# Casts of the residual stream moved from VectorE to ScalarE, and one ring of two buffers for both kinds of gate functions

## The edit

The cast of the stream to bf16 is taken out of VectorE's program and put at the end of a tick of ScalarE's; in the plan it comes two ticks after its "out" piece instead of one. The buffers SIG (for "g") and SIGE (for "gate") become two buffers that "g" and "gate" pieces take in turn, in the order in which they are placed. In the plan a "gate" no longer has to come two ticks after the "pin" of the gate before; a "g" or a "gate" has to come one tick after the second-last user of the ring (its "pin", if that user is a gate). On ScalarE a sigmoid into the ring waits for that same user: for VectorE's product of a "g", for GpSimd's addition of a "gate".

```diff
@@ tick_plan
         elif k == "cast":
-            lo = after(("out", b, x[2]), 1)
+            lo = after(("out", b, x[2]), 2)
         elif k == "gate":
             lo = max(lo, after(("cast", b, 7), 1))
-            if x[2]:
-                lo = max(lo, after(("pin", b, x[2] - 1), 2))
-            elif b:
-                lo = max(lo, after(("pin", b - 1, 7), 2))
...
+        if k in ("g", "gate") and len(sig_users) >= 2:
+            y = sig_users[-2]
+            lo = max(lo, after(y, 1) if y[0] == "g" else after(("pin",) + y[1:], 1))
         return lo
...
+        if x[0] in ("g", "gate"):
+            sig_users.append(x)
@@ program
-    SIG, SIGE = SI[:, 0:512], SI[:, 512:1024]
...
+    sig_users = [x for x in items if x[0] in ("g", "gate")]
+    sig_of = {x: SI[:, (i % 2) * 512:(i % 2 + 1) * 512] for i, x in enumerate(sig_users)}
+    sig_before = dict(zip(sig_users[2:], sig_users))
@@ scalar_program
+        def gate_buffer_free(x):
+            if x in sig_before:
+                y = sig_before[x]
+                act.wait_ge(*at("sg_made" if y[0] == "g" else "bh_ple", *y[1:]))
...
                     act.wait_ge(*at("bgate_acc", b, d))
-                    if last_gate:
-                        act.wait_ge(*at("bh_ple", *last_gate))
-                    act.activation(out=SIGE, in_=PS[bank_of[x]][:, :], func=AF.Sigmoid).then_inc(*done("bsig_made", b, d))
-                    last_gate = (b, d)
+                    gate_buffer_free(x)
+                    act.activation(out=sig_of[x], in_=PS[bank_of[x]][:, :], func=AF.Sigmoid).then_inc(*done("bsig_made", b, d))
...
+                elif x[0] == "cast":
+                    b, d = x[1], x[2]
+                    act.wait_ge(*at("bh_out", b, d))
+                    act.copy(out=HTB[:, b % 2, d, :], in_=H3[:, d, group(b) * 512:(group(b) + 1) * 512]) \
+                        .then_inc(*done("bcast_made", b, d))
@@ vector_program
-                if x[0] == "cast":
-                    b, d = x[1], x[2]
-                    dve.wait_ge(*at("bh_out", b, d))
-                    dve.tensor_copy(out=HTB[:, b % 2, d, :], in_=H3[:, d, group(b) * 512:(group(b) + 1) * 512]) \
-                        .then_inc(*done("bcast_made", b, d))
-                elif x[0] == "hn":
+                if x[0] == "hn":
                     normalise(x[1], x[2])
```

More of the change, by code:

```diff
@@ L232, in tick_plan @@
     n_item = [0]
+    sig_users = []
     never = 10 ** 9
@@ L893, in scalar_program @@
                     norm_bit(x)
-        last_g = None
-        last_gate = None
+        def gate_buffer_free(x):
+            if x in sig_before:
+                y = sig_before[x]
+                act.wait_ge(*at("sg_made" if y[0] == "g" else "bh_ple", *y[1:]))
         def keep(u):
@@ L938, in scalar_program @@
                     act.wait_ge(*at("g_acc", b, hd))
[L939 to L942, removed]
+                    gate_buffer_free(x)
+                    act.activation(out=sig_of[x], in_=PS[bank_of[x]][:, :], func=AF.Sigmoid).then_inc(*done("gsig_made", b, hd))
                 elif k == "gate":
@@ L1158, in vector_program @@
                         dve.wait_ge(*at("og_made", (m - 3) // 8, (m - 3) % 8))
-                    dve.tensor_tensor(out=SG[m % 3], in0=SIG, in1=PS[bank_of[x]][:, :], op=ALU.mult) \
+                    dve.tensor_tensor(out=SG[m % 3], in0=sig_of[x], in1=PS[bank_of[x]][:, :], op=ALU.mult) \
                         .then_inc(*done("sg_made", b, hd))
@@ L1164, in vector_program @@
                     dve.wait_ge(*at("bpin_acc", b, d))
-                    dve.tensor_tensor(out=SIGE, in0=SIGE, in1=PS[bank_of[x]][:, :], op=ALU.mult) \
+                    dve.tensor_tensor(out=sig_of[("gate", b, d)], in0=sig_of[("gate", b, d)], in1=PS[bank_of[x]][:, :],
+                                      op=ALU.mult) \
                         .then_inc(*done("bmul_made", b, d))
@@ L1327, in gpsimd_program @@
                     pool.wait_ge(*at("bmul_made", b, d))
-                    pool.tensor_tensor(out=hv, in0=hv, in1=SIGE, op=ALU.add).then_inc(*done("bh_ple", b, d))
+                    pool.tensor_tensor(out=hv, in0=hv, in1=sig_of[("gate", b, d)], op=ALU.add).then_inc(*done("bh_ple", b, d))
                 elif x[0] == "ms":
```

## The computation

```python
def stick_breaking(q, k, v):          # block of 128 queries
    z = jnp.einsum('bthd,bshd->bhts', qb, kb) * scale
    log_beta = jnp.where(causal, jax.nn.log_sigmoid(z), -jnp.inf)
    log_1m = jnp.where(causal, jax.nn.log_sigmoid(-z), 0.0)
    suffix = lax.cumsum(log_1m, axis=3, reverse=True) - log_1m
    a = jnp.exp(log_beta + suffix)
    ...                               # out = a @ v

for i in range(DEPTH):
    hn = rmsnorm(h, norm_g[i])
    ...
        q, gate = jnp.split(hn @ b_w_in[j], 2, axis=-1)
        o = stick_breaking(q, k_sh, v_sh).reshape(B, S, B_WIDTH)
        mix = (o * jax.nn.silu(gate)) @ b_w_out[j]
    h = h + mix
    h = h + jax.nn.sigmoid(h @ ple_gate_w[i]) * (p[i] @ ple_w[i])
return rmsnorm(h, final_g)
```

## The kernel as it stood

| | |
|---|---|
| time of the runs (median) | 2629.19 us |
| the profiled execution: time, span of its slowest core | 2629.28 us, 2628.2 us |
| span of the 8 cores | 2618.0 to 2628.2 us |
| mean granted TensorE clock of the cores (share of full speed) | 0.949 to 0.956 |
| busy over the span: PE, DVE, ACT, POOL | 84%, 63%, 41%, 46% |
| busy from 1400 to 1730 us (attention): PE, DVE, ACT, POOL | 257.89, 260.50, 204.87, 256.63 of 330 us |
| busy from 2540 to 2628 us (end and tail): PE, DVE, ACT, POOL | 44.23, 40.24, 17.81, 39.53 of 88 us |

### Its profile

One profiled execution on the slowest core, in us unless ns is written; L12 is line 12 of the kernel. 1 busy time (PEld: TensorE's weight loads), 2 busy tenths in 40 slices (PEclk: granted clock), 3 DMA queues, 4 the chain that ended last, 5 costly groups with the idle time before them and its releaser, 6 DMA issues.

```text
span 2628.2 us, 43545 instructions; the slowest of 8 cores (2618.0 to 2628.2 us)
## 1 busy us (share of the span) xinstructions
PE 2214.1 (84%) x11636; PEld 1051.2 (40%) x11636; DVE 1654.7 (63%) x2236; ACT 1080.5 (41%) x1978; POOL 1211.6 (46%) x1896
## 2 busy tenths in 40 slices
PE   0899999999999999999967778787877778788774
PEld 0344444444444444444433334343333334343331
DVE  0377456845575457643278877866677778877553
ACT  1233033302331134113266656655366566555341
POOL 2132002201220022003287878776577877777564
PEclk9999999999999999999989899899999899899987
DMA  7244454445444444444411134353722414435554
GB/s 177 44 69 72 64 83 79 66 74 91 68 70 80 73 73 73 74 74 70 74 30 29 19 48 66 53 82 61 109 45 36 61 27 62 63 61 81 97 110 96
DMA packets 62104, 183.02 MB, mean 70 GB/s; under 512 B 6832, under 2 KB 9136, under 8 KB 61872
## 3 DMA queue, kind: packets, MB, share of 16 engines
q0 software_dynamic: 52080, 162.22, 39.4%
q1 hardware_dynamic: 9792, 18.02, 2.3%
HBM read 334.03 MB, written 8.39 MB: 130 GB/s over the span
## 4 chain that ended last, share of the span: by engine, by line
PE 59%; POOL 15%; issue 10%; DVE 9%; ACT 4%; DMA 1%; POOLq 0%; DVEq 0%; SPq 0%; ACTq 0%
POOL MISC L1307 9%; PE ps L588 8%; PE ps L641 8%; PE ps L618 7%; PE ps L624 7%; PE ps L761 6%; PE ps L654 4%; POOL SQQ L1234 4%; PE ps L771 3%; DVE BP L1121 3%; PE ps L781 3%; PE ps L724 2%; PE ps L710 1%; PE ps L740 1%; PE ps L691 1%
## 5 line engine op out<-in xcount | busy, mean ns | idle before, releaser
L1307 POOL TENSOR_TENSOR MISC<-BP 128x512 bf16<-128x512 f32 (+3 forms) x640 | 596.2, 935 | 169.4 <-DVE BP L1117 54.2
L1207 POOL DMA_DIRECT2D RING<-wts x336 | 186.9, 557 | 907.3 <-PE ps L641 223.5
L1121 DVE TENSOR_TENSOR_SCAN BP<-ps,BP,CST 128x512 f32<-128x512 f32 x384 | 474.1, 1269 | 75.4 <-POOL BP L1311 37.4
L904 ACT ACTIVATE ps<-ps 128x512 f32<-128x512 f32 (+3 forms) x640 | 329.6, 525 | 148.1 <-PE ps L710 145.8
L710 PE MATMUL ps<-XK,MISC 128*128 128x512 bf16 (+3 forms) x640 | 234.8, 370 | 114.0 <-DVE BP L1121 74.9
L724 PE MATMUL ps<-CST,MISC 128*128 128x128 bf16 x2176 | 240.2, 229 | 95.4 <-POOL MISC L1307 92.8
L1234 POOL TENSOR_TENSOR SQQ<-SQQ 128x512 f32<-128x512 f32 x168 | 220.2, 1311 | 194.2 <-ACT SQQ L836 193.8
L919 ACT COPY HTO<-ps 128x1024 bf16<-128x1024 bf16 (+1 forms) x320 | 271.8, 849 | 10.5 <-PE ps L724 9.9
L761 PE MATMUL ps<-HTA,RING 128*128 128x512 bf16 x1024 | 256.0, 398 | 15.0 <-ACT SI L948 10.8
L724 PEld LDWEIGHTS ps<-CST,MISC 128*128 128x128 bf16 x2176 | 162.9, 101 | 245.4 <-issue 188.0
L641 PE MATMUL ps<-XK,RING 128*128 128x512 bf16 x1024 | 229.7, 387 | 11.6 <-DVE XK L1058 11.6
(11 more groups left out here) (91 smaller groups left out, 3277.1 us busy)
## 6 DMA issues: line engine op xcount, KB each, us to landing
RING<-wts POOLq DMA_DIRECT2D x240, 512.0 KB, 5.2
RING<-wts POOLq DMA_DIRECT2D x96, 320.0 KB, 4.5
H<-x SPq DMA_DIRECT2D x32, 256.0 KB, 13.1
y<-H SPq DMA_DIRECT2D x32, 256.0 KB, 5.2
SQQ<-pT POOLq DMA_DIRECT2D x4, 512.0 KB, 8.8
WP<-pT POOLq DMA_DIRECT2D x8, 256.0 KB, 7.5
HTO<-bs SPq DMA_DIRECT2D x2, 512.0 KB, 13.6
WP<-wst POOLq DMA_DIRECT2D x2, 256.0 KB, 15.6
```

The costliest lines, as they stand in the source:

```text
L904: act.activation(out=z, in_=z, func=AF.Sigmoid, scale=-float(SCALE)).then_inc(*done("sn_made", u))
L1121: dve.tensor_tensor_scan(out=P3[:, ii, 1:513], data0=PS[u % 3][:, :], data1=MASK, initial=P3[:, ii, 0:1], op0=ALU.mult, op1=ALU.bypass) \
L1307: pool.tensor_tensor(out=AA[u % 3][:, c0:], in0=P3[:, ii, c0:512], in1=P3[:, ii, c0 + 1:513], op=ALU.subtract).then_inc(*done("a_made", u))
```

## Timing with the edit

New time over old: 1.0041, so close to no change.

The kernel after took 2640.60 us (median of 5 runs), against 2630.24 us for the kernel before beside it: ratio 1.0041, 95% interval 1.0021 to 1.006, some 10.8 us slower. A gain or loss in microseconds is such a ratio times 2629.2 us.

A forecast was written before the change was run, and what follows sets the result against it. Attention stretch: no single engine bounds (PE, DVE, POOL each about 78% busy), so in-loop latency counts; tail gates: one buffer. Gains 6 + 15 + 2 = 23 us, 20 kept: 2609 us, range 2591 to 2627 us.

The forecast's parts named there:

- The second buffer would take most of ScalarE's 76.4 us of waits: Attention stretch: a second buffer removes most of ScalarE's 76.4 us waiting for GpSimd's addition; a fifth counted, 15 us gained.
- 3 of its 23 us: Whole kernel: gains sum to 23 us, 20 kept, because the plan deals pieces out by pace, not by readiness.
- The cast would gain 2 us: Attention stretch: the cast takes 38.9 us off VectorE, adds about 35 us to ScalarE, whose latency counts; 2 us gained.
- The tail would gain 6 us: Tail gates: with two buffers PE bounds a turn, some 2.4 us instead of 3.3; about seven turns gain 6 us.
- The rival of the prediction: Attention stretch: ScalarE's casts and gates delay scans half a microsecond, some 112 times; about 2662 us; slower by over 0.2%: 0.13.

## Review

### Why the prediction was wrong

**The main cause.** The change is slower because its plan lets a gate come one tick after the "pin" piece of the gate whose buffer it takes. By the program GpSimd adds two ticks after a pin and ScalarE takes up a gate one tick after its piece, so that sigmoid waits for an addition of the very same tick, and the sigmoid of the next unit stands behind it. In the plan of the change this befalls eight gates of the attention stretch, and they are the eight waits of over 4 us (4.1 to 6.2 us) among its eleven. With the casts on ScalarE and the ring of two shared buffers together, and the cast back at one tick, setting only this distance to three ticks instead of one took the ratio to the kernel before from 1.0013 to 0.9903, 28.9 us less (2632.06 and 2605.80 us); ScalarE's wait for additions fell from 47.7 us in 11 to 21.1 us in 7, by 26.6 us. That number also moves some other pieces, 23 gates by one to four ticks and parts of the norms, but gates in neighbouring ticks remain as many. With every piece left in its old tick the loss was gone as well (0.9907).

**The second buffer would take most of ScalarE's 76.4 us of waits for the addition away, and a fifth of that, 15 us, off the time.** This is the step that failed. The ring of two buffers with its new rule, alone, cost 20.2 us (ratio 1.0077). The prediction read the rule as a freed buffer and not as a distance; for the plan it set aside 3 of its 23 us. The old rule kept an addition at least one tick ahead of the next gate's sigmoid, and the new one does not: of the 76.4 us 44.2 us were left, in 11 waits of 4.0 us instead of 29 of 2.6 us. Where the plan stayed, the fifth was about right, as far as the intervals allow: with the ring put in and every piece left in its old tick, the waits fell from 77.6 us (casts moved alone) to 22.9 us, and the ratio from 0.9948 to 0.9907, 10.8 us for 54.7 us of waits, where the two intervals just touch.

**Why ScalarE's waits are the wrong sum.** By the program ScalarE runs one unit ahead of VectorE, so VectorE has one scan in hand, up to 1.27 us. When ScalarE waits for an addition of the same tick, GpSimd has first to take its difference (0.81 us in the trace of the change near 1754 us) and to add (1.27 us), and ScalarE then has to run the gate's sigmoid (0.61 us) before the unit's (0.27 to 0.6 us): an estimate from these rows is 3 us or more, against 1.27 in hand. Behind the wait that ended near 1756 us VectorE idled 3.85 us and TensorE 2.96 us. Behind six of the eight long waits VectorE idled 3.2 to 4.3 us, behind the other two 0.9 us.

The old waits were not free either: behind one of 4.28 us, near 1589 us in the kernel before, VectorE idled 2.55 us. What sets the two comparisons apart is VectorE's idle time before its scans, from 1300 to 2540 us on the slowest core. With the distance of three instead of one it fell from 157.0 to 121.7 us, by 35.3 us, and the kernel gained 28.9 us. With the ring put in and the old plan kept, where 54.7 us of ScalarE's waits went, it fell from 136.8 to 131.0 us, by 5.8 us, and the kernel gained 10.8 us. The ring alone raised it from 124.3 to 142.8 us, by 18.5 us, and cost 20.2 us. So here the time went with the engine behind more than with the one that waits; why VectorE got so little back under the old plan is not shown. Nor is this a full account: with the casts alone moved, two ticks instead of one took the same idle time from 136.8 to 123.4 us, and the kernel took the same time. A cast is different: there ScalarE waits for VectorE itself, which can go on with its next scan. With the casts alone on ScalarE it waited 71.7 us for VectorE and the kernel was 13.7 us faster.

**The cast would gain 2 us.** Undersized: casts moved alone gained 13.7 us (ratio 0.9948, 0.9928 to 0.9967), at either distance in the plan (0.9947 at two ticks). The cost on ScalarE was right: 632 ns a cast were assumed and 619 measured. What was missed, as far as the traces tell, is VectorE. There the same tile took from 415 to 2169 ns, 695 on the mean from 1300 to 2540 us, on ScalarE from 602 to 622. In the trace of the kernel before (timeline):

```profile
2323.22 1.26 POOL L1234 TENSOR_TENSOR SQQ<-SQQ 128x512 f32<-128x512 f32 x1
2323.76 1.04 DVE L1174 CAST HTA<-H 128x512 bf16<-128x512 f32 x1
```

This cast ends 0.32 us behind the addition on GpSimd that it overlaps. Of the 64 casts 22 took over 0.8 us, and each of them ends 0.28 to 0.32 us behind a subtraction or an addition on GpSimd. The Trainium skill's page "SBUF — State Buffer" (Terms) says that VectorE and GpSimd share a pair of ports, which the one holds for a whole instruction while the other is blocked, and that ScalarE has its own; these rows, and the lack of a spread on ScalarE, agree, though no run here isolates the port. That the 13.7 us come from these long casts is argued, not shown.

**The tail would gain 6 us, one turn of a gate falling from 3.3 to 2.4 us, TensorE's own time.** The turn fell to 2.99 us only. The chain of the kernel after on core 7:

```profile
2565.61 0.61 ACT SI L951
2566.22 0.35 issue
2566.56 1.90 PE ps L785 x8
2568.60 0.61 ACT SI L951
```

By the program gates and pins alternate between two PSUM banks, so the next gate's matmuls start when the sigmoid before has read its bank: sigmoid 0.61, 0.35 to start, matmuls 1.90, and the rest of the 2.99 us to the next sigmoid. Freeing the buffer made the bank the bound. The end as a whole got longer: from the last unit's sigmoid to the end it took 89.2 us (median of the eight cores) instead of 87.3, as the longer distance of the cast put a norm's matmuls among the output projections. With cast and ring, and the cast at one tick, it was 84.9 us, 2.4 us less than before, which is what seven turns give that are 0.34 us shorter each.

**The rival of the prediction**, that casts and gates hold the scans up by half a microsecond each, 112 times, to 2662 us, had the right engine but the wrong events: with the casts alone on ScalarE the kernel was 13.7 us faster, and of the 56 gates from 1300 to 2540 us only 11 waited for the addition, for 4.0 us on the mean.

**What stays open.** With the ring, a cast distance of two ticks instead of one went with 1.0041 instead of 1.0013. The intervals, 1.0021 to 1.006 and 1.0001 to 1.0025, overlap, and alone the distance cost nothing; the tail accounts for 4.3 us (89.2 against 84.9 us) of the 7.4 us, and no run separated the rest. The change itself, with its cast at two ticks, was not run with the distance of three ticks.

### What to carry to other kernels

When a second buffer loosens a rule in a static schedule, see what the rule also did: write down, in steps of the schedule, how far the release lies ahead of each wait on an in-order engine, and keep at least the slack that was there. A few long waits can cost more than many short ones, and their sum says little: here 54.7 us of waits less gave 10.8 us, and 26.6 us less gave 28.9 us. Look at the idle time of the engine behind the wait, which holds what exceeds the work that it still had in hand. Try buffer and schedule apart: here the same buffers, with the casts moved, gave 0.9907 with the old schedule and 1.0013 with the new one.

### What the runs showed of the hardware

In the stretch of the kernel after from 1748 to 1762 us an idle time of TensorE cost twice: the eight matmuls of a gate took 1.89 us before it and 2.87 us behind its 2.96 us. The busy times of the kernel after in four stretches (us, then busy us and count of PE, PEld, DVE, ACT and POOL, then the granted clock, DMA share, GB/s):

```profile
1744.00:1753.00 9.00, 8.66 (x51) 4.34 (x51) 6.59 (x8) 4.81 (x10) 6.33 (x10) 1.00 0.51 69
1753.00:1757.00 4.00, 1.04 (x9) 0.50 (x8) 0.17 (x1) 1.11 (x3) 3.20 (x8) 1.00 0.71 97
1757.00:1762.00 5.00, 5.00 (x22) 2.33 (x21) 1.63 (x3) 2.59 (x6) 1.86 (x6) 0.66 0.64 106
1762.00:1770.00 8.00, 6.16 (x38) 3.06 (x37) 5.89 (x7) 3.47 (x8) 6.47 (x8) 1.00 0.38 49
```

TensorE was busy for 1.04 of 4 us, and in the 5 us behind it the mean granted clock was 0.66, part of them at 1.2 GHz instead of 2.4. The Trainium skill's page "TensorE: Matmul & The Clock Gate" (What's actually happening) tells of a gate that passes a share of the clock's pulses according to how busy the engine was of late; these rows agree.

The eight cores, which run the same program, fell into two groups in the kernel after:

```profile
core 0: 2620.9 us, clock 0.952
core 1: 2634.5 us, clock 0.945
...
core 4: 2639.3 us, clock 0.945
...
core 7: 2620.4 us, clock 0.956
```

Three cores took 2620.4 to 2621.2 us and five 2632.8 to 2639.3 us, the longer ones at a lower mean clock, and the metric takes the slowest. The loss of the ring alone does not show this split: with the ring alone all eight took 2639.8 to 2649.0 us at 0.949 to 0.953, against 2618.0 to 2628.2 us at 0.949 to 0.956 before. What sorts the cores was not looked into.
